# Plain expert scatters into four planes, added in the tail, instead of adding scatters into the residual

**Trace summary.** The page is one execution under the profiler, slowest core; times in us unless marked ns, Lnnn a source line. Parts: engine busy times, 40 slices in busy tenths (PEclk is TensorE's granted clock), DMA queues, the critical chain, the costliest instruction groups (busy, mean ns, idle before and its releaser), DMA issues.

```text
span 1556.6 us, 38297 instructions
## 1 busy us (share of the span) xinstructions
PE 1500.9 (96%) x16286; PEld 848.6 (55%) x16286; DVE 713.2 (46%) x1601; ACT 242.9 (16%) x443; POOL 96.0 (6%) x128
## 2 busy tenths in 40 slices
PE   8999999999999999999999999999999999999788
PEld 7999999998443334433443333343333343333387
DVE  5367333444454345543445433444433344545354
ACT  5433322232100000000000000000000000001244
POOL 0000000000000000110010100001010001010000
PEclk9999999999999999999999999999999999999989
DMA  8411222353989999999999999999999999999801
GB/s 261 152 59 51 83 82 84 137 202 119 388 345 393 393 402 406 394 397 395 400 396 387 399 384 392 396 394 395 383 392 382 391 394 398 386 393 400 304 28 45
DMA packets 80394, 474.10 MB, mean 305 GB/s; under 512 B 13694, under 2 KB 18406, under 8 KB 27236
## 3 DMA queue, kind: packets, MB, share of 16 engines
q1 hardware_dynamic: 73188, 455.68, 74.4%
q0 software_dynamic: 7056, 17.56, 4.7%
q10 hardware_dynamic: 96, 0.07, 0.0%
HBM read 460.62 MB, written 20.88 MB: 309 GB/s over the span
## 4 chain that ended last, share of the span: by engine, by line
PE 56%; DMA 35%; SPq 3%; DVE 3%; ACT 1%; issue 1%; DVEq 0%; ACTq 0%
DMA raw<-w_up 32%; PE ps L2186 21%; PE ps L1837 10%; PE ps L2196 9%; PE ps L2027 3%; SPq L598 3%; PE ps L1777 3%; PE ps L1778 2%; PE ps L1779 2%; DMA raw<-w_ple_chunks 2%; PE ps L2183 1%; PE ps L1901 1%; ACT S L797 1%; DVE S L1184 1%; PE ps L2044 0%
## 5 line engine op out<-in xcount | busy, mean ns | idle before, releaser
L2186 PE MATMUL ps<-raw,xT 128*32 128x512 f32 x6072 | 671.1, 595 | 21.8 <-DMA raw<-w_up 21.5
L2186 PEld LDWEIGHTS ps<-raw,xT 128*32 128x32 f32 x6072 | 189.0, 110 | 486.8 <-issue 383.4
L2196 PE MATMUL ps<-raw,acT 128*32 128x256 f32 x6144 | 337.6, 379 | 0.2 <-DMA raw<-w_down_rows 0.2
L2196 PEld LDWEIGHTS ps<-raw,acT 128*32 128x32 f32 x6144 | 200.5, 110 | 144.4 <-issue 17.7
L1574 DVE TENSOR_SCALAR gl<-ps 128x256 f32<-128x256 f32 x96 | 34.8, 418 | 479.7 <-ACT gl L970 479.7
L1607 DVE STREAM_TRANSPOSE acT<-arow 32x192 f32<-32x192 f32 x512 | 189.3, 370 | 7.4
L1598 DVE STREAM_TRANSPOSE xT<-xg 32x256 f32<-32x256 f32 x372 | 161.9, 435 | 15.4 <-DMA xg<-m_rows,ius 9.7
L970 ACT ACTIVATE gl<-ps 128x256 f32<-128x256 f32 x96 | 29.9, 385 | 691.6 <-PE ps L2186 691.6
L1837 PE MATMUL ps<-aTh,wh 128*128 128x272 f32 x512 | 107.4, 291 | 0.0
L1837 PE MATMUL ps<-aTh,wl 128*128 128x272 f32 x512 | 106.0, 289 | 0.0
L1837 PE MATMUL ps<-aTl,wh 128*128 128x272 f32 x512 | 105.6, 288 | 0.0
(11 more groups left out here) (378 smaller groups left out, 1259.9 us busy)
## 6 DMA issues: line engine op xcount, KB each, us to landing
raw<-w_up SPq DMA_DIRECT2D x253, 1024.0 KB, 27.0
raw<-w_down_rows SPq DMA_DIRECT2D x128, 1024.0 KB, 29.1
raw<-w_mix SPq DMA_DIRECT2D x25, 1024.0 KB, 4.9
raw<-w_ple_chunks SPq DMA_DIRECT2D x4, 1024.0 KB, 30.7
ahead<-w_up SPq DMA_DIRECT2D x3, 1024.0 KB, 15.6
xin<-x_prompt SPq DMA_DIRECT2D x4, 512.0 KB, 6.8
hrow<-x_prompt SPq DMA_DIRECT2D x1, 2048.0 KB, 7.8
h_rows<-hrow SPq DMA_DIRECT2D x4, 512.0 KB, 2.6
```

The lines of the kernel that those rows point to most:

```text
L2186: ins = mmul(ps[32 * j:32 * j + 32, b, :], xT[:, k, 32 * g:32 * g + 32], w[:, 512 * q:512 * q + 512], start=False, stop=(k == UPC - 1))
L2196: ins = mmul(ps[32 * j:32 * j + 32, bank + b, 0:LB], a, raw[slot][:, D * (k % 2) + LB * q:D * (k % 2) + LB * q + LB], start=(k == 0), stop ...
```

**Old kernel.**

| what | value |
|---|---|
| time, median of 3 runs | 1559.43 us (1556.39 to 1560.81) |
| the profiled execution | 1558.41 us, span 1556.6 us |
| TensorE (PE) busy | 1500.9 us, 96% of the span |
| VectorE (DVE) busy | 713.2 us, 46% |
| GpSimd (POOL) busy | 96.0 us, 6% |
| moved by DMA | 474.10 MB, mean 305 GB/s |
| mean granted TensorE clock | 0.992 |
| DMA share from 194 to 320 us, in the mixer | 0.29 |
| residual rows `hq` in the tail, issue to landing | 13.7 us, first issue at 1469.39 us |
| transposes ahead of the gates of tiles 1, 2, 3 start at | 1494.54, 1508.32, 1522.09 us |

**Task.**

```python
hp = hp + op                                    # residual after the mixer
y_all = _moe(m_all, w_router, b_router, w_up, b_up, w_down, b_down)
...
y = ys[slot_of].reshape(T, TOP_K, D)            # 4 expert rows for each token
return jnp.einsum('tk,tkd->td', gate, y)        # weighted by softmax gates
...
hp = hp + y_all[:n_prompt].reshape(hp.shape)
hp = h + sigmoid(_rmsnorm(h, g_ple) @ w_ple_gate) * (p @ w_ple)
y_prompt = _rmsnorm(hp, g_final)
```

**Modification.** Each token now has four planes of rows in a new DRAM buffer, one for each rank of expert (1024 rows to a plane). The scatter writes a row to the plane of its rank, without addition; a second index table `dsti` holds plane and row. The planes are set to zero by four transfers during the mixer. In the tail the four rows of each token are loaded beside the residual (`yk`): VectorE adds all four for the first tile; for the others GpSimd adds pairs and VectorE the two sums. The gain and bias loads move ahead of the last down weights, three PLE weight chunks take other slots and two are rounded and split earlier, `g_mix` is loaded from 128 ready rows instead of by a broadcast, and some numbers of idle matmuls (`hold`) change.

```diff
+        yk = [at("yk0", [P, TOPK, D], F32, 10 * CB), at("yk1", [P, TOPK, D], F32, 2 * CB)]
+        yk4 = at("yk4", [P, TOPK, QD], F32, R2)
...
-        gate_r = [at("gate_r0", [P, CH], F32, R1 + 16384), raw[4], raw[5], raw[6]]
-        gate_l = [at(f"gate_l{g}", [P, CH], F32R, o) for g, o in enumerate((R1 + 16384, 4 * CB, 5 * CB, 6 * CB))]
-        gate_h = [at(f"gate_h{g}", [P, CH], F32R, o) for g, o in enumerate((R1 + 8192, 8 * CB, 9 * CB, 10 * CB))]
+        gate_r = [at("gate_r0", [P, CH], F32, R1 + 16384), raw[4], raw[5], raw[8]]
+        gate_l = [at(f"gate_l{g}", [P, CH], F32R, o) for g, o in enumerate((R1 + 16384, 4 * CB, 5 * CB, 8 * CB))]
+        gate_h = [at(f"gate_h{g}", [P, CH], F32R, o) for g, o in enumerate((R1 + 8192, 6 * CB, 7 * CB, 9 * CB))]
...
+        y_dram = nc.dram_tensor("y_rows", (TOPK * KROWS, D), F32, kind="Internal").ap()
...
-                    sp.dma_start(gmix[:], A["g_mix"].broadcast_to([P, D])).then_inc(g_in, 16)
+                    sp.dma_start(gmix[:], A["g_mix_rows"]).then_inc(g_in, 16)
...
                 if c == Z_CHUNKS + 4:
+                    for k in range(TOPK):
+                        sp.dma_start(y_dram[KROWS * k:KROWS * k + T], A["c_zero"]).then_inc(zeroed, 16)
...
-            for l in range(DNC):
-                sp.wait_ge(tiles_done, TB + 12 * nb - 16 + l + 1)
-                sp.dma_start(raw[l][:], w_dn[bass.ds(e_prev, 1), l].rearrange("e p n -> (e p) n")).then_inc(landed[l], 16)
-
-            for g in (2, 3, 4):
-                sp.wait_ge(tiles_done, TB + 12 * nb - 16 + g + 3)
-                sp.dma_start(gate_r[g - 1][:], A["w_ple_chunks"][g]).then_inc(landed[g + 2], 16)
             sp.wait_ge(xh_done, nb)
             for g in range(3):
                 sp.dma_start(bd3[NEXP * g:NEXP * g + NEXP].bitcast(F32), bs_dram[:, g % 2, 2 * FF:]).then_inc(bd_in, 16)
             sp.dma_start(gple[:], A["g_ple"].broadcast_to([P, D])).then_inc(gf_in, 16)
+            for l in range(DNC):
+                sp.wait_ge(tiles_done, TB + 12 * nb - 16 + l + 1)
+                sp.dma_start(raw[l][:], w_dn[bass.ds(e_prev, 1), l].rearrange("e p n -> (e p) n")).then_inc(landed[l], 16)
+            sp.wait_ge(tiles_done, TB + 12 * nb - 11)
+            sp.dma_start(gate_r[1][:], A["w_ple_chunks"][2]).then_inc(landed[4], 16)
+            sp.wait_ge(tiles_done, TB + 12 * nb - 10)
+            sp.dma_start(gate_r[2][:], A["w_ple_chunks"][3]).then_inc(landed[5], 16)
+            sp.wait_ge(tiles_done, TB + 12 * nb - 7)
+            sp.dma_start(gate_r[3][:], A["w_ple_chunks"][4]).then_inc(landed[8], 16)
+            y_parts = y_dram.rearrange("(k t) d -> t k d", k=TOPK)
+
+            def tile_rows(i):
+                rows = slice(P * i, P * i + P)
+                sp.dma_start(hq[i][:], h_dram[rows]).then_inc(x_in[i], 16)
+                sp.dma_start(yk[i % 2][:, 0:2, :], y_parts[rows, 0:2, :]).then_inc(x_in[i], 16)
+                sp.dma_start(yk[i % 2][:, 2:4, :], y_parts[rows, 2:4, :]).then_inc(x_in[i] if i else y_in, 16)
+
+            sp.wait_ge(scattered, 16 * nb - 16)
+            tile_rows(0)
+            sp.wait_ge(tiles_done, TB + 12 * nb)
+            tile_rows(1)
             g_final = A["g_final"].rearrange("(a d) -> a d", a=1)
             sp.wait_ge(gsum_done, 1)
             sp.dma_start(gfin[:], g_final.broadcast_to([P, D])).then_inc(gf4_in, 16)
+            sp.wait_ge(y_add, 4)
+            tile_rows(2)
             for j in range(4):
                 cols = slice(QD * j, QD * j + QD)
                 sp.dma_start(gpl4[TS * j:TS * j + TS], A["g_ple"][:, cols].broadcast_to([TS, QD])).then_inc(gf4_in, 16)
                 sp.dma_start(gfi4[TS * j:TS * j + TS], g_final[:, cols].broadcast_to([TS, QD])).then_inc(gf4_in, 16)
-            sp.wait_ge(scattered, 16 * nb - 16)
-            for i in range(NT - 1):
-                sp.dma_start(hq[i][:], h_dram[P * i:P * i + P]).then_inc(x_in[i], 16)
+            sp.wait_ge(y_add, 6)
+            tile_rows(3)
+            sp.wait_ge(gs_lo, 1)
             for j in range(4):
-                sp.dma_start(hq[4][TS * j:TS * j + TS], h_dram[SEQ:T, QD * j:QD * j + QD]).then_inc(x_in[4], 16)
+                cols = slice(QD * j, QD * j + QD)
+                sp.dma_start(hq[4][TS * j:TS * j + TS], h_dram[SEQ:T, cols]).then_inc(x_in[4], 16)
+                sp.dma_start(yk4[TS * j:TS * j + TS], y_parts[SEQ:T, :, cols]).then_inc(x_in[4], 16)
...
-                nc.gpsimd.indirect_dma_start(h_dram, bass.IndirectOffsetOnAxis(ap=index, axis=0), yrow[0:CAP], None,
-                                             bounds_check=T - 1, oob_is_err=False, compute_op=ALU.add).then_inc(scattered, 16)
+                nc.gpsimd.indirect_dma_start(y_dram, bass.IndirectOffsetOnAxis(ap=index, axis=0), yrow[0:CAP], None,
+                                             bounds_check=TOPK * KROWS - 1, oob_is_err=False).then_inc(scattered, 16)
 
             def scatter(i):
 
                 pool.wait_ge(y_done, i + 1)
                 pool.wait_ge(y_side, i + 1)
-                nc.gpsimd.tensor_copy(ius[:], rowi[:, bass.ds(i, 1)]).then_inc(pool_set, 1)
+                nc.gpsimd.tensor_copy(ius[:], dsti[:, bass.ds(i, 1)]).then_inc(pool_set, 1)
...
-            pool.wait_ge(row_step, 5)
+            pool.wait_ge(row_step, 11)
             for b in range(2, PEEL + 1):
                 pool.wait_ge(xh_done, b)
                 rows_from(rowi[0:CAP, b:b + 1])
-            pool.wait_ge(h_out, 16 * NST)
+            pool.wait_ge(zeroed, 16 * TOPK)
             pool.wait_ge(y_done, 1)
             pool.wait_ge(y_side, 1)
-            rows_to(rowi[0:CAP, 0:1])
+            rows_to(dsti[0:CAP, 0:1])
             with pool.Fori(PEEL, last) as i:
 
                 pool.wait_ge(xh_done, i + 1)
@@ -707,6 +736,11 @@
             pool.wait_ge(scattered, 16 * nb - 32)
             scatter(nb - 2)
             pool.wait_ge(scattered, 16 * nb - 16)
+            for i in range(1, NT):
+                y = yk[i % 2] if i < NT - 1 else yk4
+                pool.wait_ge(x_in[i], 64 if i < NT - 1 else 144)
+                for k in (0, 2):
+                    nc.gpsimd.tensor_tensor(y[:, k, :], y[:, k, :], y[:, k + 1, :], ALU.add).then_inc(pair_sum, 1)
...
-                    act.wait_ge(landed[g + 2], 16 * nb + 16)
-                    act.wait_ge(tiles_done, TB + 12 * nb - 4)
+                    act.wait_ge(landed[(4, 5, 8)[g - 2]], 16 * nb + 16 if g < 4 else 16 * nb)
+                    act.wait_ge(tiles_done, TB + 12 * nb - (9, 8, 6)[g - 2])
                 nc.scalar.activation(gate_h[g - 1][:], gate_r[g - 1][:], ACT.Copy).then_inc(rounded, 1)
 
             act.wait_ge(scattered, 16 * nb - 48)
@@ -1021,13 +1055,14 @@
             nc.scalar.activation(gate1[:], gcol[:, bass.ds(nb - 1, 1)], ACT.Copy)
             nc.scalar.activation(gate3[CAP:P], gside[CAP:P, :, bass.ds(nb - 1, 1)].rearrange("p s b -> p (s b)"), ACT.Copy).then_inc(pick_in, 1)
             silu(nb - 1, TB + 12 * nb - 8)
+            round_ple(2)
+            round_ple(3)
             act.wait_ge(scattered, 16 * nb - 32)
             y_copy(nb - 2, TB + 12 * nb - 4)
             act.wait_ge(pick_in, 1)
             act.wait_ge(gs_tr, 1)
             nc.scalar.activation(gT3[:], slot2(3)[0:3 * NEXP, 0:T], ACT.Copy).then_inc(gs_ev, 1)
-            for g in (2, 3, 4):
-                round_ple(g)
+            round_ple(4)
...
+                dve.wait_ge(row_mm, 3)
                 nc.vector.tensor_scalar(gcol[:, 0:NB], ps[:, 4, NB:2 * NB], 1.0 / ALPHA, None, ALU.mult).then_inc(row_step, 1)
-                nc.vector.scalar_tensor_tensor(out=padi[:], in0=ps[:, 4, 0:NB], scalar=0.0, in1=padr[:].broadcast_to([P, NB]),
+                code = ps[:, 4, 0:NB]
+                nc.vector.tensor_scalar(which[:], code, KROWS + 0.5, None, ALU.is_ge).then_inc(row_step, 1)
+                for k in (2, 3):
+                    dve.wait_ge(row_step, k)
+                    nc.vector.scalar_tensor_tensor(out=which[:], in0=code, scalar=k * KROWS + 0.5, in1=which[:], op0=ALU.is_ge,
+                                                   op1=ALU.add).then_inc(row_step, 1)
+                dve.wait_ge(row_step, 4)
+                nc.vector.scalar_tensor_tensor(out=plain[:], in0=which[:], scalar=float(-KROWS), in1=code, op0=ALU.mult, op1=ALU.add)\
+                  .then_inc(row_step, 1)
+                nc.vector.scalar_tensor_tensor(out=padi[:], in0=code, scalar=0.0, in1=padr[:].broadcast_to([P, NB]),
                                                op0=ALU.is_equal, op1=ALU.mult).then_inc(row_step, 1)
-                dve.wait_ge(row_step, 2)
-                nc.vector.scalar_tensor_tensor(out=padi[:], in0=ps[:, 4, 0:NB], scalar=-1.0, in1=padi[:], op0=ALU.add, op1=ALU.add)\
+                dve.wait_ge(row_step, 6)
+                nc.vector.scalar_tensor_tensor(out=dstf[:], in0=code, scalar=-1.0, in1=padi[:], op0=ALU.add, op1=ALU.add)\
                   .then_inc(row_step, 1)
-                dve.wait_ge(row_step, 3)
```

(103 more changed lines are left out.)

**After the run.** Change in run time: -0.4%.

The changed kernel takes 1552.21 us (median of 20 runs, 1548.76 to 1556.95) against 1558.51 us before (20 runs): a ratio of 0.996, 95% interval 0.9952 to 0.9969, or 6.3 us less. The profiled execution took 1556.83 us with a span of 1555.0 us, 4.6 us above its median, so its stages are read here as distances, and its end is not set against the medians.

The account below looks back on a forecast made before the run. Where the experts run, the prediction took the DMA engines to bound the kernel. It summed 1559.4 - 18 (loop) + 10 (tail) = 1551 us, 8 in 10 between 1538 and 1569.

Parts of the forecast that it names:

- the two terms of the sum: Expert loop and tail: 18 us off for the scatter without addition, 10 us added for a longer tail.
- The step that named the addition: Indirect queue: most of its 28 us excess is the adding scatter, as if paying its 8.7 MB twice, an estimated 22 us.
- The rival: Indirect queue: every small packet costs the excess, adding or not; nothing returns, tail's 10 us stand, 1569 us; slower overall 0.25.
- The term for the loop: Expert loop: a plain scatter gives back DMA time, capped by TensorE's 20.6 us idle; 18 us off.
- The term for the tail: Tail: gains and biases ahead of down weights, later first-tile rows and four VectorE additions delay yn; 10 us added.
- The zero fill: Zeroing the planes, 8.9 MB, falls where the DMA share was 0.29 and should hide.

**Why the prediction was right, and where its terms were not.**

The time forecast was 1551 us and the measured one 1552.2 (1558.5 before), faster as forecast. But the two terms of the sum were too small by 8 to 11 us each, and they cancelled: that the number came so close is luck.

**The main cause: the addition in the scatter, and a longer tail that gave most of it back.** With the addition alone taken out of the kernel before, it took 1530.7 us, 27.6 less than its 1558.3 on the same chip; with the addition alone put back into the changed kernel, it took 1578.2 us, 26 more than 1552.2. The rest of the change costs 19.9 us where both kernels add (1578.2 against 1558.3), and 27.6 - 6.3 = 21.3 us where neither does.

**The step that named the addition was right.** The forecast said that most of the 28 us by which the indirect queue took longer than its bytes would in the direct queue were the addition's, as if it moved its 8.7 MB twice (22 us estimated). The queue's share fell from 4.7% to 3.3% of the span, which is 22 us, with the same packets and bytes. The rival, that small indirect packets cost as much without adding, would have left the share at 4.7%. The Trainium skill says of another adding transfer, in "Collectives: The Full Stack", section "The bandwidth ceiling: the fold count and why AG ≠ RS ≠ AR": in ReduceScatter it is the second source read of the add that costs, not the add itself. The size agrees here, as 22 us is about one more pass over 8.7 MB at 394 GB/s; that a second read takes it is not shown, and the pages of the profile count 460.62 MB read from HBM with the addition and without.

**The term for the loop was too small: 18 us off, 26 to 28 measured.** The forecast capped it by TensorE's idle time between 785 and 1400 us, 20.6 us. That was the wrong measure of what TensorE could gain. In the same stretch TensorE ran 7351 matmuls after and 7047 before, and these 304 are an estimated 25 us of work, while its idle time shrank by only 16.3 us; a busy us of before held fewer matmuls (84.4 ns of busy time each against 83.1). The scatters bear this out: 18 blocks of experts took 606.6 us before and 582.6 after. The count of a fixed kind of work done in a fixed stretch was the better row. In the traces the last block's up matmuls end 22.0 us earlier in the changed kernel and 26.5 us in the one with only the addition taken out. The share of the queue accounts for 22 of the 26 to 28 us of time; where the rest comes from stays open.

**The term for the tail was too small: 10 us added, 20 to 21 measured.** The forecast counted 0.9 MB of gains and biases ahead of the last down weights, the later landing of 2.5 MB of rows, and four additions ahead of yn, VectorE's scaling of the last block's outputs by their gates. It missed two things:

- *The roundings stand ahead of the last scatter.* The forecast gave the earlier rounding of two chunks of gate weights no term. But in ScalarE's queue the rounding waited for its chunk until 1448.8 us, and behind it stood the evacuation (the copy out of PSUM) of the last block but one, whose matmuls had ended near 1436.7. VectorE's part of these rows stood behind its own step on the same chunk, the split into high and low part. The scatter, and with it the rows that the first tile needs, came that much later. With the order of roundings and splits put back the way from the last up matmul to yn fell from 49.9 to 39.7 us, and the kernel took 1545.0 us, 7 us less.
- *GpSimd's sums hold up VectorE.* The forecast said that later tiles' additions hide behind 14 us of matmuls each. With the order put back and GpSimd's sums of the planes cut to 8 columns as well, the kernel took 1537.8 us, 6.7 us less, each set against the kernel before on its own chip (4.3 us in the traces from yn to the end). VectorE's operations with two inputs in SBUF took 2.75 and 2.12 us beside GpSimd, and 0.69 us without. From yn on, the first gate matmuls began 1.6 us later beside GpSimd's sums, and at a granted clock of 0.50 instead of 1.00. The Trainium skill states the rule in "SBUF — State Buffer", section "Who interferes with whom": a VectorE instruction with two SBUF inputs contends with a GpSimd instruction that reads SBUF, and one with at most one SBUF input, outside the 2-port performance modes, does not. The trace agrees: the operation with one input in PSUM kept its 0.68 to 0.69 us.

VectorE's own sums, which the forecast put at two additions behind the last landing, cost only 1.3 us once the roundings stood in their old place, less than the intervals of the two runs tell apart: with all sums gone, the last step ahead of yn waited 1.8 us for the first tile's rows. The kernel without any sums, at 21.3 us less than the kernel before, still stays 6.3 us behind the one with only the addition taken out. This is the rest of the change, among it loads and the order of transfers; which part of it costs the time stays open.

**The zero fill hides, but elsewhere than forecast.** The forecast put it where the DMA share was 0.29, from 194 to 320 us; its four transfers were issued at 156.9 us, ahead of that stretch. Between 36 and 194 us the DMA share rose from 0.26 to 0.43 (87 to 143 GB/s) and TensorE's busy time stayed within 1 us (154.45 and 153.45); the first expert matmuls begin at 404.7 us, before at 404.0.

**What to carry to other kernels.**

Where DMA bounds the loop, price an adding transfer by its share of the engines, not by its bytes counted once or by its latency, and price a gain by how much work of one kind a stretch holds, not by the idle time of the waiting engine. When work is moved forward in an in-order queue, ask what stands behind it and whether it waits for a landing: here a rounding moved forward held the scatter that the whole tail waited for. Sums given to GpSimd are not free for a VectorE that reads two SBUF tensors at that time, here 0.69 us that became 2.12 and 2.75.

**What was not expected of the hardware.**

- An adding indirect scatter of up to 96 rows landed 9.0 us after its issue and a plain one 7.6 us (medians of 30), so its latency showed little of its price; over the run the 31 scatters took 22 us more of all 16 engines.
- GpSimd's issue of the scatter took 1.45 us with the addition and 0.98 without, in the two kernels' rows.
- A GpSimd addition of 128x1024 float32 took 2.86 us on average in the tail of the changed kernel, and VectorE's of the same size 1.22 us (median) with GpSimd's sums cut.
